# MLP in four groups of 16 row blocks, with the last down product in three passes over columns

**Profiler page.** How to read it: one execution, slowest core, us unless ns; L and a number is a source line. 1 busy time by engine, 2 the same in 40 slices (tenths; PEclk the granted TensorE clock), 3 DMA queues, 4 the chain that set the end, 5 groups by cost and what they waited for, 6 DMA issues and landing times.

```text
span 1388.0 us, 23962 instructions; the slowest of 8 cores (1380.0 to 1388.0 us)
## 1 busy us (share of the span) xinstructions
PE 1307.4 (94%) x8791; PEld 640.5 (46%) x8946; DVE 548.9 (40%) x1017; ACT 317.4 (23%) x592; POOL 118.9 (9%) x211
## 2 busy tenths in 40 slices
PE   4969899999999999999999999999999999999992
PEld 1434344444444444444444444444444444444441
DVE  3673565634441242233134224323412422331488
ACT  4605564554432100200110110020011002002232
POOL 1221111100000000000000000000000000000000
PEclk9989999999999999999999999999999999999996
DMA  8978567677439444444444444444444444444115
GB/s 193 226 160 157 96 117 146 128 221 145 77 59 171 72 67 76 76 65 73 76 71 68 76 73 67 75 76 68 71 76 73 67 75 77 66 73 76 31 48 211
DMA packets 43392, 135.99 MB, mean 98 GB/s; under 512 B 8288, under 2 KB 10464, under 8 KB 42720
## 3 DMA queue, kind: packets, MB, share of 16 engines
q0 software_dynamic: 25488, 89.73, 40.0%
q1 hardware_dynamic: 17792, 44.73, 11.0%
HBM read 201.37 MB, written 12.11 MB: 154 GB/s over the span
## 4 chain that ended last, share of the span: by engine, by line
PE 86%; issue 3%; SPq 3%; DMA 3%; DVE 2%; ACT 1%; POOL 0%; DVEq 0%; ACTq 0%; POOLq 0%
PE psum L532 34%; PE psum L543 33%; PE psum L503 9%; PE psum L401 6%; SPq L282 3%; PE psum L458 2%; DMA arena<-arena 2%; PE psum L435 1%; DMA arena<-xs 1%; DVE arena L734 0%; DVE arena L938 0%; POOL arena L341 0%; PE psum L482 0%; DVE arena L818 0%; PE psum L408 0%
## 5 line engine op out<-in xcount | busy, mean ns | idle before, releaser
L543 PE MATMUL psum<-arena 128*128 128x512 bf16 (+1 forms) x3011 | 471.1, 316 | 5.2 <-DVE arena L900 1.4
L532 PE MATMUL psum<-arena 128*128 128x512 bf16 (+1 forms) x3015 | 470.4, 316 | 3.0
L543 PEld LDWEIGHTS psum<-arena 128*128 128x128 bf16 x3072 | 231.2, 98 | 245.1 <-issue 3.5
L900 DVE TENSOR_TENSOR arena<-psum,arena 128x512 f32<-128x512 f32 (+1 forms) x432 | 220.4, 533 | 313.2 <-PE psum L543 257.2
L532 PEld LDWEIGHTS psum<-arena 128*128 128x128 bf16 x3072 | 230.9, 98 | 242.3 <-issue 1.1
L711 ACT ACTIVATE arena<-arena 128x512 bf16<-128x512 f32 (+1 forms) x192 | 90.0, 499 | 792.1 <-DVE arena L926 792.1
L926 DVE SCALAR_TENSOR_TENSOR arena<-psum,arena 128x512 f32<-128x512 f32 (+1 forms) x192 | 97.2, 533 | 372.8 <-PE psum L532 367.5
L401 PE MATMUL psum<-arena 128*128 128x512 bf16 (+1 forms) x1043 | 166.6, 319 | 3.5 <-DVE arena L775 2.1
L401 PEld LDWEIGHTS psum<-arena 128*128 128x128 bf16 x1056 | 83.6, 98 | 85.8 <-issue 8.8
L503 PE MATMUL psum<-arena 128*128 128x512 bf16 (+1 forms) x754 | 120.3, 320 | 1.1 <-ACT arena L679 0.4
L503 PEld LDWEIGHTS psum<-arena 128*128 128x128 bf16 x768 | 58.3, 99 | 63.2 <-issue 4.4
(11 more groups left out here) (56 smaller groups left out, 385.5 us busy)
## 6 DMA issues: line engine op xcount, KB each, us to landing
arena<-w_up POOLq DMA_DIRECT2D x64, 512.0 KB, 5.2
arena<-w_down POOLq DMA_DIRECT2D x64, 512.0 KB, 5.2
arena<-arena SPq DMA_DIRECT2D x128, 100.0 KB, 3.5
arena<-w_in POOLq DMA_DIRECT2D x24, 512.0 KB, 9.5
arena<-xr SPq DMA_DIRECT2D x4, 2176.0 KB, 12.1
arena<-xs SPq DMA_DIRECT2D x16, 512.0 KB, 11.8
arena<-w_out POOLq DMA_DIRECT2D x16, 512.0 KB, 6.4
y<-arena SPq DMA_DIRECT2D x16, 512.0 KB, 3.1
```

What stands on the lines that cost most here:

```text
L532: ins = eng.matmul(bank(b, n), W16[slot][:, c, :], H2T[:, c, c0:c0 + n], start=(c == 0), stop=(c == 15))
L543: ins = eng.matmul(bank(b, n), lhs, AT[:, f, c0:c0 + n], start=(f == 0), stop=(f == 7))
L900: eng.tensor_tensor(out=X1[d][:, c0:c0 + n], in0=bank(b, n), in1=X1[d][:, c0:c0 + n], op=ALU.add).then_inc(s_read["dve"], 1)
```

**Old kernel.**

| what | before |
|---|---|
| time, median of 3 | 1386.6 us (1386.1 to 1519.04) |
| profiled execution, its time and its span | 1389.08 us, 1388.0 us |
| TensorE (PE) busy | 1307.4 us, 94% of the span |
| VectorE (DVE) busy | 548.9 us, 40% |
| ScalarE (ACT) busy | 317.4 us, 23% |
| share of PE in the chain that ended last | 86% |
| issue to landing of a 512 KB block of w_up or w_down | 5.2 us, median |

**Task.**

```python
def rmsnorm(x, g):
    y = xf * lax.rsqrt(jnp.mean(xf * xf, axis=-1, keepdims=True) + EPS)
    return (y * g).astype(x.dtype)

def sq_relu_mlp(h, w_up, w_down):          # D_MODEL 2048, D_FF 8192
    a = jax.nn.relu(jnp.einsum('btd,df->btf', h, w_up))
    return jnp.einsum('btf,fd->btd', a * a, w_down)

x = x + mixer(rmsnorm(x, norm_mix_g), ...)
x = x + sq_relu_mlp(rmsnorm(x, norm_ffn_g), w_up, w_down)
y = rmsnorm(x, final_norm_g)
```

**Modification.** The MLP has four groups of 16 blocks in place of eight of 8; a down product accumulates 16 matmuls in PSUM instead of 8, and w_down is packed so that one block is 128 output features by 16 row blocks. In the last group the 16 down blocks stay on chip: nine in the ring, seven in the space of H2T, loaded once the last up product is done. The down product then runs over all 16 of them three times: pass A for the columns 512 to 1087, pass B for 0 to 383, pass C for 384 to 511. Columns of A are scaled and stored during B, those of B during C. In pass C four feature blocks share a bank, ScalarE multiplies by the norm's gain, and VectorE multiplies four blocks at once by the reciprocal root.

```diff
+NG, GF = 4, 16
+CA, CB0, CC0 = (512, 576), (0, 384), (384, 128)
+NLATE = 7
+        WL = [view(o_ht + i * 4096, BF16, D) for i in range(NLATE)]
-        AT = view(o_hc, BF16, 8 * NTOK).rearrange("p (c t) -> p c t", c=8)
+        AT = view(o_hc, BF16, 16 * NTOK).rearrange("p (c t) -> p c t", c=16)
+        SQL = [view(o_z + 8 * NTOK * 4 + s * 2304, F32, 576) for s in range(2)]
...
 def gpsimd_program():
+            eng.wait_ge(s_unit, done(("up", NG - 1, GF - 1, 2)))
+            for i in range(NLATE):
+                eng.dma_start(out=WL[i], in_=wdn_d[64 - NLATE + i]).then_inc(s_wl[i], 16)
...
 def tensor_program():
+            for d in range(16):
+                wd = last_block(d)
+                for tb in (1, 2):
                     c0, n = TBK[tb]
                     if d == 0:
+                        eng.wait_ge(s_at, 48 * (NG - 1) + 48)
+                    b = begin(("da", d, tb))
+                    last_down(bank(b, n), wd, c0, n).then_inc(s_unit, 1)
+            for d in range(16):
+                wd = last_block(d)
+                c0, n = CB0
+                b = begin(("db", d))
+                last_down(bank(b, n), wd, c0, n).then_inc(s_unit, 1)
+                if d == 1:
+                    last_squares(1, 512, 512, ACC_A)
+                    last_squares(2, 1024, 64, ACC_A)
+            for q in range(4):
+                c0, n = CC0
+                b = begin(("dc", q))
+                for i in range(4):
+                    wd = last_block(4 * q + i)
+                    ins = last_down(bank(b)[:, n * i:n * i + n], wd, c0, n)
+                    if q == 0 and i == 2:
+                        last_squares(0, CB0[0], CB0[1], ACC_B)
+                ins.then_inc(s_unit, 1)
+            b = begin(("ss", 2, 3))
+            eng.wait_ge(s_acc, ACC_C)
+            for i in range(4):
+                ins = eng.matmul(bank(b, 128), onesf, ACC4[:, 128 * i:128 * i + 128], start=(i == 0), stop=(i == 3))
+            ins.then_inc(s_unit, 1)
...
 def scalar_program():
+            for q in range(4):
+                eng.wait_ge(s_read["dve"], RANK[("dc", q)])
+                ...
+                last_square("c", q, src, dst.rearrange("p (d t) -> p d t", d=4))
+                if q == 0:
+                    last_rsqrt(0, *CB0)
+                if q < 3:
+                    eng.wait_ge(s_sq, SQ_LAST[("c", q)])
+                    times_g(q)
+            last_rsqrt(3, c0, n)
+            eng.wait_ge(s_sq, SQ_LAST[("c", 3)])
+            times_g(3)
...
 def vector_program():
-            for n, (d, tb) in enumerate(DN_LAST):
-                eng.wait_ge(s_read["dve"], RANK[("dn", 6, d, tb)])
-                mix_add(("dn", 7, d, tb), d, tb)
-                if n >= 1:
-                    take_square(2, *DN_LAST[n - 1])
-                if tb == 1 and d >= 4:
-                    scale_out(d - 4, 0)
-                if tb == 2 and d % 4 == 3:
-                    scale_out(12 + d // 4, 0)
-            take_square(2, *DN_LAST[-1])
-            for tb in (1, 2):
-                for d in range(16):
-                    scale_out(d, tb)
+            for d in range(16):
+                for tb in (1, 2):
+                    last_add(("da", d, tb), d, *TBK[tb])
+                if d >= 2:
+                    add_square(ACC[:, 512:NTOK], SQL[(d - 1) % 2], SQ_LAST[("a", d - 1)])
+            add_square(ACC[:, 512:NTOK], SQL[1], SQ_LAST[("a", 15)])
+            for d in range(16):
+                last_add(("db", d), d, *CB0)
+                if d >= 2:
+                    add_square(ACC[:, 0:384], SQL[(d - 1) % 2][:, 0:384], SQ_LAST[("b", d - 1)])
+                for i in range(2 if d >= 4 else 0):
+                    if na_out < 16:
+                        scale_out(na_out, *CA, RSI[(2, 2)], ("a", na_out))
+                        na_out += 1
+            add_square(ACC[:, 0:384], SQL[1][:, 0:384], SQ_LAST[("b", 15)])
+            for q in range(4):
+                eng.tensor_tensor(out=x, in0=bank(b).rearrange("p (d t) -> p d t", d=4), in1=x, op=ALU.add).then_inc(s_read["dve"], 1)
+                if q == 3:
+                    scale_out(nb_out, *CB0, RSI[(2, 0)], ("b", nb_out))
+                    nb_out += 1
+                if q >= 1:
+                    add_square(ACC4, SQL[q % 2][:, 0:512], SQ_LAST[("c", q)])
+                for i in range((0, 5, 5, 5)[q]):
+                    scale_out(nb_out, *CB0, RSI[(2, 0)], ("b", nb_out))
+                    nb_out += 1
+            for q in range(4):
+                eng.wait_ge(s_rs, RSI[(2, 3)])
+                eng.wait_ge(s_yg, 4 * q + 4)
+                eng.tensor_tensor(out=x, in0=x, in1=bc(RSB[:, c0:c0 + n], [[0, 4], [1, n]]), op=ALU.mult).then_inc(s_y, 1)
...
-    wdn = f(f(w_down)[0].reshape(8, 8, 128, 8, 256).transpose(0, 3, 2, 1, 4).reshape(64, 128, D))
+    wdn = f(f(w_down)[0].reshape(4, 16, 128, 16, 128).transpose(0, 3, 2, 1, 4).reshape(64, 128, D))
```

More of the change, by code:

```diff
@@ L127, in build @@
         W16 = [r.rearrange("p (c e) -> p c e", c=16) for r in RING]
-        W8 = [r.rearrange("p (c e) -> p c e", c=8) for r in RING]
+        WL = [view(o_ht + i * 4096, BF16, D) for i in range(NLATE)]
+        WL16 = [r.rearrange("p (c e) -> p c e", c=16) for r in WL]
         HT = view(o_ht, BF16, 16 * NCOL).rearrange("p (c t) -> p c t", c=16)
@@ L152, in build @@
         RR = [view(o_z + 8 * NTOK * 4 + s * 2048, F32, 512) for s in range(3)]
+        SQL = [view(o_z + 8 * NTOK * 4 + s * 2304, F32, 576) for s in range(2)]
         ACC = view(o_z + 8 * NTOK * 4 + 3 * 2048, F32, NTOK)
+        ACC4 = ACC[:, 512:1024]
         def bank(b, n=512):
@@ L192, in build @@
         WO_ORDER = [(d, tb) for d in range(14) for tb in range(3)] + [(d, tb) for tb in range(3) for d in (14, 15)]
-        DN_LAST = [(d, tb) for tb in range(3) for d in range(16)]
-        SS_AFTER = {(1, 1): 0, (7, 2): 1, (15, 2): 2}
         for d, tb in WO_ORDER:
             unit(("wo", d, tb), "dve")
-        for g in range(8):
-            for f in range(8):
+        for g in range(NG):
+            for f in range(GF):
                 for tb in range(3):
@@ L203, in build @@
                     unit(("up", g, f, tb), "dve")
-            if g < 7:
+            if g < NG - 1:
                 for d in range(16):
@@ L207, in build @@
                         unit(("dn", g, d, tb), "dve")
[L208 to L212, removed]
+        for d in range(16):
+            for tb in (1, 2):
+                unit(("da", d, tb), "dve")
+        for d in range(16):
+            unit(("db", d), "dve")
+            if d == 1:
+                unit(("ss", 2, 1), "act")
+                unit(("ss", 2, 2), "act")
+        unit(("ss", 2, 0), "act")
+        for q in range(4):
+            unit(("dc", q), "dve")
+        unit(("ss", 2, 3), "act")
         def done(name):
@@ L219, in build @@
         LAST += [done(("wo", d, 2)) for d in range(16)]
-        for g in range(8):
-            LAST += [done(("up", g, f, 2)) for f in range(8)]
-            LAST += [done(("dn", g, 2 * i + 1, 2)) for i in range(8)]
+        for g in range(NG):
+            LAST += [done(("up", g, f, 2)) for f in range(GF)]
+            if g < NG - 1:
+                LAST += [done(("dn", g, d, 2)) for d in range(16)]
         BLK_WO, BLK_UP = 24, 40
@@ L228, in build @@
                 RSI[(k, tb)] = 3 * k + tb + 1
+        RSI[(2, 1)], RSI[(2, 2)], RSI[(2, 0)], RSI[(2, 3)] = 7, 8, 9, 10
         s_unit = sem("unit_done")
@@ L232, in build @@
         s_w = [sem("w_in%d" % i) for i in range(NR)]
+        s_wl = [sem("w_late_in%d" % i) for i in range(NLATE)]
         s_x0 = [sem("x0_in%d" % i) for i in range(8)]
@@ L250, in build @@
         s_y, s_out, s_copy = sem("y_ready"), sem("y_out"), sem("hist_out")
+        s_yg = sem("y_times_g")
         def sync_program():
@@ L307, in sync_program @@
             n_out = 2
-            for tb, (c0, n) in enumerate(TBK):
+            for k, (c0, n) in enumerate((CA, CB0)):
                 for d in range(0, 16, 2):
-                    eng.wait_ge(s_y, 16 * tb + d + 2)
+                    eng.wait_ge(s_y, 16 * k + d + 2)
                     src = X1Q[d // 4].rearrange("p (d t) -> p d t", d=4)[:, d % 4:d % 4 + 2, c0:c0 + n]
@@ L313, in sync_program @@
                     n_out += 1
+            c0, n = CC0
+            for q in range(4):
+                eng.wait_ge(s_y, 33 + q)
+                src = X1Q[q].rearrange("p (d t) -> p d t", d=4)[:, :, c0:c0 + n]
+                eng.dma_start(out=y_d[:, 4 * q:4 * q + 4, c0:c0 + n], in_=src).then_inc(s_out, 16)
+                n_out += 1
             eng.wait_ge(s_out, 16 * n_out)
@@ L326, in load_w @@
                 else:
-                    g, i = divmod(b - BLK_UP, 16)
-                    src = wup_d[8 * g + i] if i < 8 else wdn_d[8 * g + i - 8]
+                    g, i = divmod(b - BLK_UP, 32)
+                    src = wup_d[16 * g + i] if i < 16 else wdn_d[16 * g + i - 16]
                 if b >= NR:
@@ L379, in gpsimd_program @@
```

(142 more changed lines are left out.)

**Forecast.** TensorE was taken to bound the MLP, with the gain at the end: TensorE done at 1363 us plus 12 us of scaling, stores and close gives span 1375, 13 under 1388; time 1386.6 - 13 = 1374 us, range 1367 to 1382.

**Outcome.** Run time went down by 0.75%.

| | before | after |
|---|---|---|
| time, median | 1386.98 us (4 runs) | 1376.49 us (4 runs) |
| ratio to before | 1 | 0.9925, 95% interval 0.9902 to 0.9947 |
| profiled execution: span | 1388.0 us | 1375.0 us |
| VectorE busy | 548.9 us | 449.3 us |
| start of the MLP in the trace | 413.07 us | 410.82 us |

What follows compares the result with a forecast made beforehand.

Steps and rivals of the forecast that it cites:

- all columns but 128 scaled under later matmuls: End of the kernel: after the change only the last 128 columns would be scaled without later matmuls over them.
- TensorE bounds the MLP and its columns stay, so the groups themselves bring little: MLP: TensorE is the limit, its matmul columns stay and with them nearly all the time; halved VectorE additions don't count.
- The 1.5 us that the forecast gave to fewer idle stretches: MLP lines, with 5.2 and 3.0 us of TensorE idle before: the change was given 1.5 us of it.
- TensorE ends at 1363 us: TensorE's end: 1362.4 us, less 1.5, plus about 2.1 us of sums of squares in its stream, makes 1363 us.
- the unbroken stretch of products that ended at 1357.8 us: Before: 512-column products taken to run unbroken to 1357.8 us, then 128 products of 64 columns at 36 ns, 4.6 us.
- The last scaling ends 8.3 us after TensorE's last product, and stores and close add 3.8: Kernel's end: VectorE's last scaling 8.3 us after the last product, then stores about 2.5 us and close 1.3 us.
- Late weight blocks or short passes might starve TensorE: Last group: seven late weight blocks or short passes cost 15 us or more, time about 1390 us; no separate chance given.
- 13 us less: Whole kernel: span 1375 us against 1388, so the time 1386.6 - 13 = 1374 us.

**Why the prediction was right, and where its sum was off.**

The forecast was 1374 us, 13 less than before; measured were 1376.49 us against 1386.98, 10.5 less. The main cause of the gain is this: before, VectorE's work for the last group (additions, sums of squares, scalings; 69.5 us before, 66.6 us after) was too long for the 59 us down phase of an 8-block group, so TensorE waited for it and 22.6 us stood behind TensorE's last product. Now it lies beside a down phase of 120.5 us, cut so that the 576 columns of the first pass are scaled while TensorE works, and 14.2 us stand behind. The forecast had all columns but 128 scaled under later matmuls; that did not come true for the 384 columns of the second pass, of whose sixteen scalings eleven stood behind the last product. The whole gain needs both halves of the change. From the start of the MLP to the end the traces show, in us:

| kernel | to TensorE's last product | behind it | in all | against before |
|---|---|---|---|---|
| before | 952.3 | 22.6 | 974.9 | |
| groups of 16 alone, old order at the end | 947.7 | 22.2 | 970.0 | -5.0 |
| three passes alone, groups of 8 | 960.6 | 18.0 | 978.5 | +3.6 |
| both | 950.0 | 14.2 | 964.2 | -10.7 |
| both, with pass C's additions ahead | 950.0 | 12.5 | 962.5 | -12.5 |

The longer groups alone gain ahead of the last product: before, TensorE stood idle for 3.7 of the last 7.8 us up to its last product, and with the longer groups it runs unbroken. On top of them the passes cost some 2.2 us there and take 8.0 us off behind. Without them the passes cost some 8.2 us there, with one wait of 8.50 us for VectorE in it, and take only 4.6 us off behind. What the smaller parts of the change bring by themselves (four feature blocks in one bank, the gain on ScalarE) no run shows.

Point by point:

- *TensorE bounds the MLP and its columns stay, so the groups themselves bring little.* Right: the first fourteen phases of 8 blocks take 827.8 us before, and as many products of the same shapes 827.95 us after, though VectorE's additions from PSUM halve. The 1.5 us that the forecast gave to fewer idle stretches didn't come; in their place stands one new wait of 1.52 us, since pass A waits for the squares of the 64-column block before it starts (with the longer groups alone, where each column block waits for its own squares, there is no such wait). But the forecast let the groups count for that 1.5 us only. With the old order at the end, the longer last group alone took 5.0 us off: it gives VectorE time. And without it the passes lose 3.6 us. The forecast's account of the passes was right for passes of that length, and didn't say so.
- *TensorE ends at 1363 us.* Right in size: 949.93 us after the start of the MLP were forecast, 949.97 measured. The last down product took 120.5 us: two phases of 59.0 us, sums of squares of 1.19 and 0.86 us (2.1 us were forecast), and 0.5 us more. But errors cancel in it: the missing 1.5 us and the new wait of 1.52 us stand against three terms counted too high. One sum of 1.08 us was in the stream of before already. A product of 64 columns takes 30 ns (128 of them took 3.90 us in an unbroken run), not 36, 0.7 us for 128. And the unbroken stretch of products that ended at 1357.8 us before was not of 512 columns alone: only 72 products of 64 columns (8 + 24 + 16 + 16 + 8) are recorded behind it, so 56 were in it, 1.7 us that the forecast counted twice. That is 3.5 us on either side, the 0.5 us included, so the hit on this term is luck.
- *The last scaling ends 8.3 us after TensorE's last product, and stores and close add 3.8.* This is the term that was mis-sized: 10.8 and 3.5 us. The forecast added up VectorE's work in pass C, the last 128 columns (with two slips that weigh little: 256 x 53 ns is 13.6 us, not 13.7, and there are seven additions of 0.7 us, not eight), gave 8.3 us without more working, and didn't follow VectorE's program order. The reciprocal root for the 384 columns was ready while VectorE stood idle, 3.3 us before the first scaling that needs it; that scaling stood behind an addition and a sum that were not ready. Five scalings then stood ahead of the last addition, which began 2.7 us behind its product, and the last sum of squares, root and scalings came after it. With the same work in another order the last addition began 0.6 us after its product and the last scaling ended 8.6 us behind it, near the forecast's size.
- *Late weight blocks or short passes might starve TensorE.* They did not: the seven late blocks landed within 25.4 us of their issue, and TensorE stood for 0.4 us in all between the start of pass A and its last product. A product of 128 columns took some 55 ns: pass C begins at about 1345.9 us, where VectorE takes the last product of pass B, and (1360.79 - 1345.9 - 0.86) / 256 is 55 ns.
- *13 us less.* The profiled spans differ by 13.0 us, the forecast number, but 2.25 us of that lie ahead of the MLP and are scatter: on the slowest cores of the six traces (before, after twice, and three variants) it began anywhere from 410.8 to 416.2 us, with the same changed kernel once at 410.8 and once at 413.9. From the start of the MLP on the gain is 10.7 us.

The Trainium skill, in "VectorE: DVE Perf Modes", section "The TRN2 errata", gives an addition of N float32 columns (N + 151)/0.96 ns, so a part that doesn't shrink with N. The traces agree: 682 to 692 ns for 512 columns, 549 and 558 for 384, 754 for 576 and 215 to 223 for 64. By these rows a 64-column step costs a third of a 512-column one for an eighth of the columns, so the change's pairing of 64 with 512 columns in one sum, and of four blocks of 128 in one addition, saves VectorE instructions (143 to 121 from the start of the last down product on, 69.5 to 66.6 us) where it is the limit.

**What to carry to other kernels.**

An engine that is idle for most of a kernel can be the limit in its last phase, when all that follows the last products is queued on it: set its work in that phase against the length of the phase, not its share of the span. Before cutting the last phase into passes, see that each pass is longer than the other engine's work under it; here the same cut gained 5.8 us on a phase of 118 us and lost 3.6 us on one of 59 us. In such an overlap follow the program order of the engine and not only the sum of its work: an operation that others wait for belongs ahead of those that nobody waits for.

**What the runs showed of the hardware.**

TensorE's clock fell in the waits at the very end, and the last sum of squares paid for it. The stretch of that sum, before and after (columns as above; the granted clock stands behind the column of POOL):

```profile
1370.70:1371.50 0.80, 0.66 (x2) 0.50 (x2) 0.80 (x2) 0.00 (x0) 0.00 (x0) 0.50 0.05 18
```

```profile
1365.90:1368.10 2.20, 2.05 (x8) 1.78 (x8) 2.20 (x5) 0.00 (x0) 0.00 (x0) 0.51 0.37 131
```

In the kernel before, a float32 sum over 64 columns took 0.33 us in the stream at 421.77 us, with a granted clock of 1.00, and 0.66 us here, behind 5.38 us of idle time, with a granted clock of 0.50 (the level of 1.2 GHz). A sum over 512 columns took 1.10 us in that kernel, at 1360.60 us and full clock; in the kernel after, the same number of columns, in four pieces, took 2.05 us behind 5.17 us of idle time at 0.51, and also 2.05 us, at 0.50, when the idle time before them was cut to 3.06 us. So the shorter wait saved its own length and nothing of the clock. With passes alone, the sum of 384 columns took 1.62 us behind 8.50 us of idle time, at 0.50, against 0.86 us in an unbroken stream at 1.00, and the 104 products of 128 columns behind it took 70 ns each, against 57 (208 in 11.78 us).
